# Modulation columns by pairs, two kept weight rows, and logits from two products

### What is the reference?

```python
# opening of the first block
mod = silu(c) @ ada_w + ada_b                     # 6 x 1024 values from one row c
sh1, sc1, g1, sh2, sc2, g2 = split(mod, 6)
u = rms_norm(x, mix_pre_g) * (1.0 + sc1) + sh1
proj = u @ w_in
...
# attention of the second block: 16 heads of width 64
q, k, v, f_logit = split(h @ fox_w_in)
logits = (q * 64 ** -0.5) @ k.T + c[:, None] - c[None, :]     # c: running sum of log-sigmoid
p = softmax(where(causal, logits, -inf))
out = p @ v
mixed = out @ fox_w_out
```

### Which lines change?

It does three things. In the opening, the shift columns come from TensorE directly, with a 128 x 128 block of `ada_start` as the weights and one column of `c` moving; all scale pieces go to VectorE; pieces are loaded, reduced and used by pairs (two tiles of `u` at a time), with the first chunks' products of each pair placed between the pairs; `x` comes in two halves. In the attention, `q_twice` holds a head's high part twice (both halves of the partitions), `k_both` holds a head's high part in one half and its low part in the other, so that one product gives high x high and high x low together, and a second one with `q_lo` (other half zero) gives low x high; the copies and subtractions that make them are one per head and stand in several units. The output projection keeps the last row tile of two chunks aside instead of one.

```diff
-    ADA_DVE, ADA_PE = (1, 3, 5, 6), (0, 2, 4, 7)
+    ADA_PAIRS = ADA_FIRST // 2
...
+    def ada_scale_dve(dve, pair):
+        piece = ada_start[:, ADA_PAIRS + pair]
+        part = ps[1][:, pair % 2 * ADA_COLS:(pair % 2 + 1) * ADA_COLS]
+        dve.wait_ge(ada_start_landed[ADA_PAIRS + pair], 16)
+        for k in range(KT):
+            if k == 0:
+                ins = nc.vector.tensor_scalar(part, piece[:, 0, :], cvec[:, 0:1], None, ALU.mult)
+            else:
+                dve.wait_ge(v_ada0.sem, v_ada0.at(f"l{pair}_{k - 1}"))
+                ins = nc.vector.scalar_tensor_tensor(part if k < KT - 1 else ada_acc0[:, pair, :], piece[:, k, :],
+                                                     cvec[:, k:k + 1], part, ALU.mult, ALU.add)
...
+    def ada_columns_dve(dve, pair):
+        dve.wait_ge(p_ada0.sem, p_ada0.at(f"sums{pair}"))
...
+    def ada_shift_pe(pe, pair):
+        pe.wait_ge(ada_start_landed[pair], 16)
+        if pair:
+            pe.wait_ge(v_ada0.sem, v_ada0.at(f"mod{pair - 1}"))
+        for h in range(ADA_COLS // P):
+            j = pair * (ADA_COLS // P) + h
             for k in range(KT):
+                nc.tensor.matmul(ps[2][:, j:j + 1], ada_start[:, pair, k, h * P:(h + 1) * P], cvec[:, k:k + 1],
+                                 start=(k == 0), stop=(k == KT - 1))
+    def ada_scale_sums_pe(pe, pair):
+        pe.wait_ge(v_ada0.sem, v_ada0.at(f"l{pair}_{KT - 1}"))
...
+    def first_tiles_dve(dve, N, pair):
+        tiles = (2 * pair, 2 * pair + 1)
+        for n in tiles:
...
# loads
-        sp_.dma_start(x[:], xT).then_inc(x_landed, 16)
+        sp_.dma_start(x[:, 0:KT // 2, :], xT[:, 0:KT // 2, :]).then_inc(x_landed, 16)
+        sp_.dma_start(x[:, KT // 2:KT, :], xT[:, KT // 2:KT, :]).then_inc(x_rest_landed, 16)
...
-        for p in range(ADA_FIRST):
-            if p == ADA_FIRST - 1:
-                load_chunk(0, 0, wait=False, at_=places[0])
+        load_first(ADA_PAIRS)
+        load_first(0)
+        load_chunk(0, 0, wait=False, at_=places[0])
+        load_first(ADA_PAIRS + 1)
+        load_chunk(1, 1, wait=False, at_=places[1])
+        load_first(1)
+        load_chunk(2, 2, wait=False, at_=places[2])
+        for pair in (2, 3):
+            load_first(ADA_PAIRS + pair)
+            load_first(pair)
...
# TensorE, opening
-        gemm_pair_first(pe, 0, [ps[mix_bank(0, 0)][:], ps[mix_bank(0, 1)][:], ps[5][:]],
-                        lambda k: pe.wait_ge(N0.vl.sem, N0.vl.at("lo", k)))
+        def first_pair_pe(pair, chunks):
+            for k in (2 * pair, 2 * pair + 1):
+                pe.wait_ge(N0.vl.sem, N0.vl.at("lo", k))
+                for g in chunks:
+                    first_chunk_pe(g, k)
+        ada_shift_pe(pe, 0)
+        ada_scale_sums_pe(pe, 0)
...
+        ada_shift_pe(pe, 1)
+        ada_scale_sums_pe(pe, 1)
+        first_pair_pe(0, range(GROUP - 1))
+        ada_shift_pe(pe, 2)
+        ada_scale_sums_pe(pe, 2)
+        first_pair_pe(1, range(GROUP - 1))
+        ada_shift_pe(pe, 3)
+        ada_scale_sums_pe(pe, 3)
+        for pair in range(2):
+            first_pair_pe(pair, range(GROUP - 1, GROUP))
+        for pair in range(2, 4):
+            first_pair_pe(pair, range(GROUP))
...
# VectorE, opening
+        ada_scale_dve(dve, 0)
+        ada_scale_dve(dve, 1)
+        ada_columns_dve(dve, 0)
...
+        first_tiles_dve(dve, norms[0], 0)
+        ada_columns_dve(dve, 1)
+        ada_scale_dve(dve, 2)
+        first_tiles_dve(dve, norms[0], 1)
+        ada_columns_dve(dve, 2)
+        ada_scale_dve(dve, 3)
+        first_tiles_dve(dve, norms[0], 2)
+        ada_columns_dve(dve, 3)
+        first_tiles_dve(dve, norms[0], 3)
...
# attention: logits
-            for j, (l_, r_) in enumerate(tri(qh[a][:, qs], ql[a][:, qs], kh[:, ks], kl[:, ks])):
-                nc.tensor.matmul(ps[4 + n % 2][:, ks], l_, r_, start=(j == 0), stop=False)
+            for j, q in enumerate((q_twice, q_lo)):
+                nc.tensor.matmul(ps[4 + n % 2][:, ks], q[i % 2][a][:, qs], k_both[i % 2][a][:, ks], start=(j == 0), stop=False)
...
# output projection behind the attention: two rows kept
-                           banks=(0, 1, 2, 4, 5), width=4, kept=(a_fg, "last_row", [last_row[:, j, :] for j in range(2)]),
+                           banks=(0, 1, 2, 4, 5), width=4, kept=(a_fg, "last_row", [[last_row[:, n, j, :] for j in range(2)] for n in range(2)]),
...
# ScalarE: the high parts
-                for a in range(2):
+                for a in heads:
                     rows = slice(a * FOX_D, (a + 1) * FOX_D)
-                    ins = A(q_hi[i % 2][a][rows, :], ps[0][rows, :], ACT.Identity, scale=-float(FOX_D) ** -0.5)
+                    for o in range(2):
+                        ins = A(q_twice[i % 2][a][o * FOX_D:(o + 1) * FOX_D, :], ps[0][rows, :], ACT.Identity,
+                                scale=-float(FOX_D) ** -0.5)
+            elif what == "k":
+                for a in heads:
+                    rows = slice(a * FOX_D, (a + 1) * FOX_D)
+                    ins = A(k_both[i % 2][a][rows, :], ps[1][rows, :], ACT.Identity)
...
# VectorE: the low parts, and where they stand among the units
-                v_qlow.did(V.tensor_tensor(k_lo[i % 2][:], ps[1][:], k_hi[i % 2][:].bitcast(f32), ALU.subtract), "kl")
+                    ins = V.tensor_tensor(k_both[i % 2][a][other, :], ps[1][rows, :], k_both[i % 2][a][rows, :].bitcast(f32),
+                                          ALU.subtract)
...
+                fox_prob_low(i, n)
+                if ahead[0] < PAIRS:
+                    fox_divided(*ahead)
                 if i and n == 0:
                     fox_add_rows(i - 1, 1)
-                fox_prob_low(i, n)
-                if i and n == 0:
                     fox_rest(i - 1)
...
-                if i + 1 < PAIRS and n in (1, 3):
-                    fox_low(i + 1, "ql" if n == 1 else "kl")
-                if ahead[0] < PAIRS:
-                    fox_divided(*ahead)
+                if i + 1 < PAIRS and n in (2, 3):
+                    fox_low(i + 1, "ql", n - 2)
+                if i + 1 < PAIRS and n in (4, 5):
+                    fox_low(i + 1, "kl", n - 4)
```

More of the change, by code:

```diff
@@ L217, in build @@
     a_lo = place("a_lo", KT * T, f32r, [KT, T])
-    q_hi, q_lo, k_hi, k_lo = [[place(f"{n}{b}", T, f32r) for b in range(2)] for n in ("q_hi", "q_lo", "k_hi", "k_lo")]
-    q_hi, q_lo = [[(t[b], qz[2 * j + b]) for b in range(2)] for j, t in enumerate((q_hi, q_lo))]
+    q_twice = [[place(f"q_twice{b}{a}", T, f32r) for a in range(2)] for b in range(2)]
+    k_both, q_lo = [[(place(f"{n}{b}", T, f32r), qz[2 * j + b]) for b in range(2)] for j, n in enumerate(("k_both", "q_lo"))]
     fv = place("fv", T)
@@ L230, in build @@
     pr = [place(f"pr{i}", T) for i in range(2)]
+    last_row = place("last_row", 4 * P, f32r, [2, 2, P])
     assert here[0] <= mix_end
@@ L271, in build @@
     ADA_BODY = 4
-    ADA_DVE, ADA_PE = (1, 3, 5, 6), (0, 2, 4, 7)
-    v_ada0 = Steps(ctx, nc, "ada0_dve", [f"l{p}_{k}" for p in ADA_DVE for k in range(KT)] + ["mod"])
-    a_ada0 = Steps(ctx, nc, "ada0_act", [f"r{p}" for p in ADA_PE])
+    ADA_PAIRS = ADA_FIRST // 2
+    links = lambda pair: [f"l{pair}_{k}" for k in range(KT)]
+    columns = lambda pair: [f"mod{pair}", f"a{pair}"]
+    v_ada0 = Steps(ctx, nc, "ada0_dve", links(0) + links(1) + columns(0) + columns(1) + links(2) + columns(2) + links(3) + columns(3))
     q_n0 = Steps(ctx, nc, "n0_poolsq", [f"sq{n}" for n in range(1, KT)])
-    p_ada0 = Steps(ctx, nc, "ada0_pe", [f"r{p}" for p in ADA_PE] + ["sums"])
+    p_ada0 = Steps(ctx, nc, "ada0_pe", [f"sums{pair}" for pair in range(ADA_PAIRS)])
     s_ada = Steps(ctx, nc, "ada_dve", [f"piece{i}" for i in range(ADA_BODY)])
@@ L486, in norm_act @@
                     act.wait_ge(x_landed, 16)
+                elif n == KT // 2:
+                    act.wait_ge(x_rest_landed, 16)
                 if n >= 2 and N.post:
@@ L613, in fill @@
                     pe.wait_ge(self.ready.sem, self.ready.at("lo", k))
-                if self.kept and (n, k) == (0, KT - 2):
+                if self.kept and n < len(self.kept[2]) and k == KT - 2:
                     S, step, _ = self.kept
@@ L625, in finish @@
             if self.kept:
-                weights[0] = self.kept[2]
+                weights[:len(self.kept[2])] = self.kept[2]
             if self.busy:
@@ L635, in finish @@
                 last = nc.tensor.matmul(self.out(n), wh, self.lo(k), start=False, stop=True)
-                if n or not self.kept:
+                if not self.kept or n >= len(self.kept[2]):
                     last.then_inc(gemm_done, 1)
@@ L703, in ada_dve_pieces @@
                     s_ada.did(ins, f"piece{s}")
[L705 to L710, removed]
-            for k in range(KT):
[L712 to L735, removed]
-        for h in range(ADA_COLS // P):
[L737 to L756, removed]
+    def ada_scale_dve(dve, pair):
[9 more added lines that the diff above has]
```

(137 more changed lines are left out.)

24 lines of the change are left out of this document (6 added, 18 removed).

### What does the profiler show before the change?

How to read it: one execution, slowest core, us unless ns; L and a number is a source line. 1 busy time by engine, 2 the same in 40 slices (tenths; PEclk the granted TensorE clock), 3 DMA queues, 4 the chain that set the end, 5 groups by cost and what they waited for, 6 DMA issues and landing times.

```text
span 2231.9 us, 26833 instructions
## 1 busy us (share of the span) xinstructions
PE 2179.8 (98%) x9588; PEld 1707.0 (76%) x9588; DVE 1116.3 (50%) x1982; ACT 664.0 (30%) x1142; POOL 1497.8 (67%) x741
## 2 busy tenths in 40 slices
PE   7999999999999999999999999999999999999997
PEld 3877777868888887788867888886787777888885
DVE  6889984984333104777643222105877835222102
ACT  3413335122222103444442111104555534111100
POOL 5868675757777887645379777886333258777785
PEclk9999999999999999999999999999999999999999
DMA  6323223633323332222123333332222122333332
GB/s 248 101 84 95 78 83 122 250 128 103 94 91 92 99 104 85 86 76 76 48 95 95 94 94 94 99 103 81 65 67 67 58 69 82 94 94 94 94 104 85
DMA packets 56371, 215.98 MB, mean 97 GB/s; under 512 B 6216, under 2 KB 6216, under 8 KB 53088
## 3 DMA queue, kind: packets, MB, share of 16 engines
q1 hardware_dynamic: 52992, 206.96, 28.8%
q10 hardware_dynamic: 3296, 7.91, 1.0%
HBM read 212.70 MB, written 2.15 MB: 96 GB/s over the span
## 4 chain that ended last, share of the span: by engine, by line
PE 76%; DVE 11%; POOL 5%; issue 3%; ACT 2%; DMA 2%; SPq 0%; DVEq 0%; POOLq 0%; ACTq 0%
PE ps L370 60%; DVE y L2035 5%; PE ps L602 2%; POOL w_lo L979 2%; POOL w_hi L973 2%; DMA raw<-in_wstream 2%; PE ps L407 2%; PE ps L1283 1%; PE ps L393 1%; PE ps L1191 1%; PE ps L394 1%; PE ps L397 1%; DVE qk L2046 1%; PE ps L1314 1%; PE ps L1420 1%
## 5 line engine op out<-in xcount | busy, mean ns | idle before, releaser
L979 POOL TENSOR_TENSOR w_lo<-raw,w_hi 128x1024 fp32r<-128x1024 f32 x335 | 815.5, 2434 | 200.3 <-ACT w_hi L1878 176.4
L973 POOL TENSOR_TENSOR w_hi<-raw,ones 128x1024 fp32r<-128x1024 f32 x304 | 580.7, 1910 | 402.9 <-DMA raw<-in_wstream 402.4
L370 PE MATMUL ps<-u_hi,w_hi 128*128 128x512 f32 x1760 | 715.8, 407 | 6.1 <-DVE qk L2046 2.4
L370 PE MATMUL ps<-u_lo,w_hi 128*128 128x512 f32 x1760 | 695.5, 395 | 0.0
L370 PE MATMUL ps<-u_hi,w_lo 128*128 128x512 f32 x1760 | 695.1, 395 | 0.0
L370 PEld LDWEIGHTS ps<-u_hi,w_hi 128*128 128x128 f32 x1760 | 331.4, 188 | 85.9 <-issue 6.2
L370 PEld LDWEIGHTS ps<-u_hi,w_lo 128*128 128x128 f32 x1760 | 330.2, 188 | 80.5
L370 PEld LDWEIGHTS ps<-u_lo,w_hi 128*128 128x128 f32 x1760 | 331.0, 188 | 75.7 <-issue 3.6
L370 PE MATMUL ps<-f_hi,w_hi 128*128 128x512 f32 x528 | 208.6, 395 | 0.0
L370 PE MATMUL ps<-f_lo,w_hi 128*128 128x512 f32 x528 | 208.6, 395 | 0.0
L370 PE MATMUL ps<-f_hi,w_lo 128*128 128x512 f32 x528 | 208.5, 395 | 0.0
(11 more groups left out here) (366 smaller groups left out, 2905.5 us busy)
## 6 DMA issues: line engine op xcount, KB each, us to landing
raw<-in_wstream SPq DMA_DIRECT2D x342, 512.0 KB, 3.6
ada_buf<-in_ada SPq DMA_DIRECT2D x16, 1024.0 KB, 6.1
ada_start<-in_ada SPq DMA_DIRECT2D x8, 1024.0 KB, 16.8
cbc<-decay_rows ACTq DMA_DIRECT2D x7, 512.0 KB, 3.7
x<-in_xT SPq DMA_DIRECT2D x1, 2048.0 KB, 8.2
bc<-gate_rows ACTq DMA_DIRECT2D x4, 512.0 KB, 5.3
out_T<-x ACTq DMA_DIRECT2D x8, 256.0 KB, 2.2
prm<-in_params SPq DMA_DIRECT2D x1, 357.5 KB, 3.0
```

Of the source, the lines that this page charges most:

```text
L370: last = nc.tensor.matmul(out, a, b, start=(start and k == 0 and i == 0), stop=(stop and k == nk - 1 and i == 2))
L973: g.tensor_tensor(w_hi[slot][:], raw[slot][:], ones[:, 0:1].to_broadcast([P, D]), ALU.mult).then_inc(chunk_hi, 1)
L979: g.tensor_tensor(w_lo[slot][:], raw[slot][:], w_hi[slot][:].bitcast(f32), ALU.subtract).then_inc(chunk_split, 1)
```

### How long did it take before?

| What | Value |
|---|---|
| Time, median of 3 runs | 2236.34 us (2234.01 to 2236.71) |
| The profiled execution's own time | 2233.94 us |
| Its span | 2231.9 us |
| PE busy | 2179.8 us (98% of the span) |
| PEld, DVE, ACT, POOL busy | 76%, 50%, 30%, 67% |
| Chain that ended last | PE 76%, DVE 11%, POOL 5% |
| Mean granted TensorE clock | 0.993 of full |
| DMA, mean over the span | 97 GB/s |

### What did the forecast say?

The prediction took TensorE to bound the attention and summed 10.5 us there, 2.6 us at the projection and 3 us in the opening to 16 us, from 2236.3 to about 2220 us, range 2211 to 2229 us.

### Did it help?

About level: a run takes 0.36% more time than it did.

| | Before | Changed |
|---|---|---|
| Time, median | 2235.55 us (8 runs, 2232.49 to 2236.71) | 2243.15 us (8 runs, 2241.94 to 2245.43) |
| Ratio to before | | 1.0036, 95% interval 1.0028 to 1.0045 |
| Span of the profiled execution | 2231.9 us | 2240.8 us |
| PE busy, share | 2179.8 us, 98% | 2178.7 us, 97% |
| Mean granted clock | 0.993 | 0.993 |

The kernel became slower by 7.6 us, 0.4%. The forecast was 16 us faster.

What follows compares the result with a forecast made beforehand.

Steps and rivals of the forecast that it cites:

- forecast 3 us won: Opening: the first three chunks were to end near 53 us instead of 58.5 us, a net gain of about 3 us.
- work moves into TensorE's earlier idle time: Opening: two tiles' products placed between the modulation's pairs were to fill time in which TensorE had idled before.
- 19 us forecast: Opening: 64 f32 shift-column matmuls, 128 instructions, were to take some 19 us, most of it before the last piece lands.
- its 0.15 us for one instruction: Opening: the price behind the columns' some 19 us; four such f32 instructions had taken 0.61 us.
- the way to the other side: Opening: columns at the lower clock and pairs waiting in turn could lose 15 us; chance of a slower kernel 0.04.
- 2.5 us were forecast: Opening's end: three slots coming back together were to expose the fifth chunk's load and split for about 2.5 us.
- forecast 10.5 us won: Attention: 64 units each lose one logits product, at an estimated mean of 0.165 us, about 10.5 us in all.
- I expect most of the 10.5 us to stay won: Attention: a few more short ScalarE and VectorE operations per pair were to cost little of the 10.5 us.
- VectorE's 72% busy share: Attention: VectorE was 72% busy before the change, given as the reason that most of the gain would stay.
- forecast 2.6 us won: Output projection: the second kept row frees its slot earlier, removing nearly all of a 2.6 us wait for a split chunk.
- The rival that the prediction named, 2243 us: Opening loses 15 us and new VectorE waits eat half the attention's gain, about 2243 us; chance of slower 0.04.

### Why was the prediction wrong?

The main cause of the slower time is the new opening. With the opening alone put back as it was, the kernel took 2236.7 us instead of 2243.2 us, and in a second pair of kernels that differ in the opening only the difference was 6.5 us. The rest is an attention that lost 5.3 us in its turns, nearly made good by 3 to 5 us from the second row tile kept aside for the projection and by the last turn.

**The opening: forecast 3 us won, 6.4 us lost.** The step that failed was "work moves into TensorE's earlier idle time". There was hardly any. Before the change, TensorE started at 12.0 us and its gaps up to the first products at 41.2 us add up to 3.2 us. After it, TensorE starts at 14.3 us, since the first shift piece is now loaded behind a scale piece, and then works without a gap until the third chunk ends at 64.0 us, 5.5 us later than before, not at 53 us as forecast. By the traces the 5.5 us consist mainly of:

- the later start: 2.3 us;
- the modulation on TensorE: 26.0 us (22.6 us shift columns, 3.4 us sums) against 23.3 us for rows and columns before, 2.7 us more;
- the 72 products of the first three chunks: 21.9 us instead of 17.3 us, 4.6 us more, since the ones right behind each block of columns start 0.43 us apart (1.2 GHz) and not 0.23 us. Before, they ran in one stretch, all 0.23 us apart;
- the sum of squares, 0.8 us more;
- less the gaps (3.2 us) and the matmuls that only kept TensorE busy (2.0 us), which went; the list adds up to 5.2 us.

The list holds for these two executions. In the profiles of two other kernels that have the old opening, seven and eight of the 72 products start 0.43 us apart too, and the third chunk ends at 59.4 and 60.2 us; in four profiles with the new opening it ends at 63.7 to 64.6 us.

The list also hides how much of the new opening is the lower clock. Up to 34.5 us the instructions of the columns start 0.21 us apart and the products 0.43 us, the pace at 1.2 GHz; at 2.4 GHz the columns start 0.11 us apart. By these distances, as an estimate, the 128 instructions would take 14 us instead of 22.6 us at the higher clock, and the 72 products 17 us instead of 21.9 us: some 13 us of the 49.7 us are the clock's. For the rows of the old opening, whose instructions start 0.43 or 0.22 us apart, the same estimate gives 5 us. No run had the new opening at the higher clock, and not all of the 13 us would be won, since other engines' waits (9.1 us where most of the columns were left out) come up behind.

The prediction came near the columns' time (19 us forecast, 22.6 us measured) by luck: its 0.15 us for one instruction lies between the 0.11 us at the higher clock and the 0.21 us at which two thirds of them ran. It set them against idle time instead of against the rows that they replace, and left out that short stretches of products between blocks of one-column matmuls may each begin at the lower clock, as they did here. It named the lower clock only for the columns, as the way to the other side. That TensorE's columns were on the path was shown by leaving out seven eighths of them: the third chunk ended 10.2 us earlier and the time fell by 8.5 us. That the columns alone cause the lower clock was not borne out: without most of them 24 of the 72 products still ran 0.43 us apart, as many as with them, though behind gaps. What sets the clock in this opening stays open. Three slots that come back together cost a wait of 1.2 us at the fifth chunk, where 2.5 us were forecast.

**The attention: forecast 10.5 us won, 5.3 us lost.** The size of the removed work was right: eight products per turn, 2 x (0.11 + 0.12 + 0.18 + 0.23) = 1.3 us. The step that failed was "I expect most of the 10.5 us to stay won", which took VectorE's 72% busy share for slack. A turn went from 26.64 to 27.42 us. The cause was the place of two things in VectorE's program, which runs in order: the next pair's second low part of q behind a softmax division, and the adding of the last result rows behind another; TensorE waited 11.2 us for the two. Moving the first alone shifted the wait to the second (2.4 us became 8.7 us) and won nothing that could be measured. Moving both brought the turn to 26.63 us and the kernel to 2236.9 us. That is still the turn of before: TensorE's transposes then wait for VectorE's probabilities (8.4 us in 13 places, against 0.7 us in two before), and the chain that ended last runs through VectorE and ScalarE alone for a whole turn, where before it ran through TensorE alone. In no kernel measured here was a full turn shorter than before: with the old opening, both moves and the two kept tiles the time was 2230.4 us, 4.1 us below before, about what the second kept tile is worth. Which operation of VectorE or ScalarE would have to go for a shorter turn was not tried.

**The projection: forecast 2.6 us won.** This held. With only the first chunk's last row tile kept aside, as before, the time was 3.1 us higher, and its trace 3.7 to 4.2 us behind; the excess over the wait is a stretch at the lower clock that followed it.

The rival that the prediction named, 2243 us, has the right time but other shares: it put 15 us of loss on the opening and left the attention half of its gain. Of its two conditions for the opening the lower clock came, for two thirds of the columns; that every pair would wait in turn for its load, VectorE and the columns did not, as no row of TensorE between 14.3 and 64.0 us names a wait. That its sum came out is luck.

### What carries over to other kernels?

Before counting on idle time of the engine that bounds a stage, add up its gaps in that very stretch, and price its instructions at the clock that they may get there: here one instruction of the columns took 0.11 or 0.21 us. Work taken off it pays only while no other engine's loop is as long, which a busy share of 72% doesn't tell: here TensorE's turn of 26.64 us hid a loop between VectorE and ScalarE of nearly the same length. When operations are spread over several blocks of an engine that runs in order, ask for each one which wait now stands ahead of it and who needs its result. Two waits in a row had to be removed together here before either showed.

### What did the runs show of the hardware?

A block of 32 one-column f32 instructions with 128 x 128 weights took 6.8 to 7.0 us at the beginning, 0.21 us each from start to start, and 4.5 to 4.8 us later, where it ran at 0.11 us each until the granted clock fell to 1.2 GHz inside the block (at 37.9 and at 48.1 us) and at 0.21 us each from there on. The rows show TensorE without a pause at both places: in this trace a busy engine did not keep its clock.
